# Hybrid mixer and SwiGLU layer on eight cores: the last tile's second down-projection half taken block by block, and no waits of TensorE for itself in the down projection

### Which function is being tuned?

```python
proj = einsum('bsd,dc->bsc', x, w_in)             # pooling group | u | v
pool_out = (pooled(proj[..., :512]) @ pool_w) * pool_scale
sgu_out = u * (W_s @ layer_norm(v) + b)           # causal, in chunks of 128 tokens
mix = concatenate([pool_out, sgu_out]) @ w_out
h = layer_norm(alpha * x + mix)                   # ln1, rows of 1024
x = layer_norm(alpha * h + (silu(gate) * up) @ w_down)   # gate, up = h @ w_gate_up, d_ff = 2816; ln2
```

### What was edited?

In the down projection, all chunks of a half but the first now list their four PSUM banks as written only, and no longer as read and written, so that the task does not wait for the chunk before it on the same engine. In the last tile the loop over chunks stops after the first half. The second half is done by a new function: TensorE takes all 22 matmuls of block 0, then of block 1, of block 2, and of block 3 in two quarters of 256 columns; VectorE adds, takes the statistics, applies the norm and stores each block by itself. The statistics of block 3 are taken in four pieces, two of them already after the first half, and its normalised rows are finished and stored in two halves.

```diff
@@ -172,6 +172,7 @@
         LR = 16
         lnst = sb("lnst", [128, LR, 16], F32)
         mhalf = sb("mhalf", [128, 1], F32)
+        lnz = sb("lnz", [128, 24], F32)
         xT = sb("xT", [128, 8, 512], BF16)
         gvr = sb("gvr", [128, 2, 512], F32)
         vh = sb("vh", [128, 4, 512], BF16)
@@ -652,7 +653,8 @@
                 keep(mt, j)
             bd = None
             rs = [ln_new() for _ in range(4)]
-            for c, (half, kg) in enumerate(chunks):
+            last = mt == NMT - 1
+            for c, (half, kg) in enumerate(chunks[:NG] if last else chunks):
                 issue_to(mt * NS + NJ + c + RING - 1)
                 if kg == 0:
                     bd = [bank_hold() for _ in range(4)]
@@ -667,8 +669,9 @@
                                 ins = t.matmul(ps[:, bd[b], :], lhsT=aT[:, k, b * 128:(b + 1) * 128],
                                                rhs=ring[:, s, 512 * kk:512 * kk + 512], start=(k == 0), stop=(k == NJ - 1))
                         return ins
+                    banks = [bn(b_) for b_ in bd]
                     S.task("pe", f_dn, reads=[f"ring{s}"] + [f"aT{4 * kg + kk}" for kk in range(nk)],
-                           excl=[bn(b_) for b_ in bd])
+                           writes=banks if kg else (), excl=() if kg else banks)
 
                 post = None
                 if kg == NG - 1:
@@ -685,9 +688,96 @@
                             ln_stats(rs[b], half, hr[:, hs, half * 512:(half + 1) * 512], f"h{hs}")
                             if half == 1:
                                 ln_fin(rs[b], 2)
+                        if last:
+                            hs = (mt * 4 + 3) % H_RING
+                            for q in range(2):
+                                S.task("dve", lambda v, q=q: v.bn_stats(out=lnz[:, 6 * q:6 * q + 6],
+                                                                        in_=hr[:, hs, q * 256:(q + 1) * 256]),
+                                       reads=[f"h{hs}"], writes=[f"lnz{q}"])
                 run_slot(fill[NJ + c] + [(pe, post, 0)])
                 keep(mt, NJ + c)
-            return [it_ln2(mt, b, rs[b]) for b in range(4)]
+            if not last:
+                return [it_ln2(mt, b, rs[b]) for b in range(4)]
+            ffn_end(mt, rs)
+            return []
+
+        def ffn_end(mt, rs):
+
+
+            issue_to(NMT * NS)
+            bks = [bank_hold() for _ in range(5)]
+            slots = [slot_of[mt, NJ + NG + kg] for kg in range(NG)]
+
+            def down(b, c0, c1, bk, kgs, first):
+                def f(t):
+                    for kg in kgs:
+                        for kk in range(DN_GROUPS[kg]):
+                            k = 4 * kg + kk
+                            ins = t.matmul(ps[:, bk, 0:c1 - c0], lhsT=aT[:, k, b * 128:(b + 1) * 128],
+                                           rhs=ring[:, slots[kg], 512 * kk + c0:512 * kk + c1],
+                                           start=(k == 0), stop=(k == NJ - 1))
+                    return ins
+                S.task("pe", f, reads=[f"ring{slots[kg]}" for kg in kgs] +
+                       [f"aT{4 * kg + kk}" for kg in kgs for kk in range(DN_GROUPS[kg])],
+                       writes=() if first else [bn(bk)], excl=[bn(bk)] if first else ())
+
+            def add(b, c0, c1, bk):
+                hs = (mt * 4 + b) % H_RING
+                z = hr[:, hs, 512 + c0:512 + c1]
+                S.task("dve", lambda v: v.scalar_tensor_tensor(
+                    out=z, in0=z, scalar=ALPHA, in1=ps[:, bk, 0:c1 - c0], op0=ALU.mult, op1=ALU.add),
+                    reads=[f"h{hs}"], excl=[bn(bk)], writes=[f"h{hs}"])
+                return z, f"h{hs}"
+
+            def center(r, src, name):
+                S.task("dve", lambda v: v.scalar_tensor_tensor(out=src, in0=src, scalar=lnst[:, r, 12:13], in1=g2B[:],
+                                                               op0=ALU.subtract, op1=ALU.mult),
+                       reads=[name, f"lnmv{r}", "g2B"], writes=[name])
+
+            def finish(r, gb, name, parts):
+                hs = gb % H_RING
+                for c0, c1 in parts:
+                    pn = f"{name}_{c0}"
+                    S.task("dve", lambda v, c0=c0, c1=c1: v.scalar_tensor_tensor(
+                        out=hr[:, hs, c0:c1], in0=hr[:, hs, c0:c1], scalar=lnst[:, r, 15:16], in1=b2B[:, c0:c1],
+                        op0=ALU.mult, op1=ALU.add), reads=[name, f"lnrs{r}", "b2B"], writes=[pn])
+                    out_toks.append(S.dma("sp", out_d[gb * 128:(gb + 1) * 128, c0:c1], hr[:, hs, c0:c1], reads=[pn]))
+
+            for b in range(4):
+                if b == 0:
+                    for kg in range(NG):
+                        down(b, 0, 512, bks[b], [kg], kg == 0)
+                elif b < 3:
+                    down(b, 0, 512, bks[b], range(NG), True)
+                else:
+                    down(b, 0, 256, bks[3], range(NG), True)
+                    down(b, 256, 512, bks[4], range(NG), True)
+            for b in range(3):
+                z, name = add(b, 0, 512, bks[b])
+                ln_stats(rs[b], 1, z, name)
+                ln_fin(rs[b], 2)
+                hs = (mt * 4 + b) % H_RING
+                center(rs[b], hr[:, hs, :], name)
+                if b == 2:
+                    break
+                finish(rs[b], mt * 4 + b, name, [(0, D)])
+            r, gb = rs[3], mt * 4 + 3
+            for q in range(2):
+                z3, name3 = add(3, 256 * q, 256 * q + 256, bks[3 + q])
+                S.task("dve", lambda v, q=q, z3=z3: v.bn_stats(out=lnz[:, 12 + 6 * q:18 + 6 * q], in_=z3),
+                       reads=[name3], writes=[f"lnz{2 + q}"])
+                if q == 0:
+                    finish(rs[2], mt * 4 + 2, name, [(0, D)])
+            S.task("dve", lambda v: v.bn_aggr(out=lnst[:, r, 12:14], in_=lnz[:].rearrange("p (c s) -> p c s", s=6)),
+                   reads=[f"lnz{q}" for q in range(4)], writes=[f"lnmv{r}"])
+            S.task("dve", lambda v: v.tensor_scalar(out=lnst[:, r, 14:15], in0=lnst[:, r, 13:14], scalar1=EPS,
+                                                    scalar2=None, op0=ALU.add),
+                   reads=[f"lnmv{r}"], writes=[f"lnve{r}"])
+            S.task("pool", lambda g: g.tensor_tensor(out=lnst[:, r, 15:16], in0=lnst[:, r, 14:15], in1=mhalf[:],
+                                                     op=ALU.pow),
+                   reads=[f"lnve{r}", "mhalf"], writes=[f"lnrs{r}"])
+            center(r, hr[:, gb % H_RING, :], name3)
+            finish(r, gb, name3, [(0, 512), (512, D)])
 
         prologue()
         bks = v_first()
```

### What does the profiler show before the change?

One profiled execution on the slowest core, in us unless ns is written; L12 is line 12 of the kernel. 1 busy time (PEld: TensorE's weight loads), 2 busy tenths in 40 slices (PEclk: granted clock), 3 DMA queues, 4 the chain that ended last, 5 costly groups with the idle time before them and its releaser, 6 DMA issues.

```text
span 2534.6 us, 34452 instructions; the slowest of 8 cores (2531.2 to 2534.6 us)
## 1 busy us (share of the span) xinstructions
PE 2442.0 (96%) x11578; PEld 1120.2 (44%) x11812; DVE 1496.0 (59%) x2378; ACT 455.3 (18%) x721; POOL 154.4 (6%) x289
## 2 busy tenths in 40 slices
PE   5899999999999999999999999999999999999996
PEld 2344444444444444444444444444444444444442
DVE  4662755637566474765737566475764738566453
ACT  1211221112111121221112111121121212211110
POOL 2111100000000000000000000000000000000000
PEclk8899999999999999999999999999999999999998
DMA  9689885536345363443545445363454534444362
GB/s 205 134 144 200 221 201 175 179 118 183 127 134 168 129 183 125 158 146 129 175 133 158 140 135 168 125 196 119 140 160 135 181 125 155 142 138 157 117 203 79
DMA packets 106876, 389.00 MB, mean 153 GB/s; under 512 B 12240, under 2 KB 12496, under 8 KB 104400
## 3 DMA queue, kind: packets, MB, share of 16 engines
q1 hardware_dynamic: 95760, 338.24, 40.0%
q0 software_dynamic: 10944, 48.53, 12.6%
HBM read 384.40 MB, written 50.86 MB: 172 GB/s over the span
## 4 chain that ended last, share of the span: by engine, by line
PE 92%; DMA 3%; DVE 3%; issue 2%; ACT 0%; POOL 0%; DVEq 0%; ACTq 0%; POOLq 0%; SPq 0%
PE ps L574 24%; PE ps L577 24%; PE ps L667 23%; PE ps L512 9%; PE ps L415 4%; PE ps L485 4%; PE ps L380 4%; DMA sb_ring<-w_down 1%; PE ps L549 1%; DMA sb_aT<-wpT 1%; PE ps L463 0%; DMA scr_dn<-sb_ring 0%; DVE sb_lnst L227 0%; DVE sb_hr L242 0%; DVE sb_hr L245 0%
## 5 line engine op out<-in xcount | busy, mean ns | idle before, releaser
L574 PE MATMUL ps<-sb_hT,sb_ring 128*128 128x512 bf16 x2777 | 661.6, 379 | 6.2 <-DVE sb_t1r L470 3.1
L577 PE MATMUL ps<-sb_hT,sb_ring 128*128 128x512 bf16 x2740 | 660.1, 379 | 4.0
L667 PE MATMUL ps<-sb_ring,sb_aT 128*128 128x512 bf16 x2748 | 630.1, 379 | 20.2 <-PE ps L667 2.4
L574 PEld LDWEIGHTS ps<-sb_hT,sb_ring 128*128 128x128 bf16 x2816 | 275.5, 98 | 337.2 <-issue 5.9
L667 PEld LDWEIGHTS ps<-sb_ring,sb_aT 128*128 128x128 bf16 x2816 | 265.8, 98 | 356.9 <-issue 62.1
L577 PEld LDWEIGHTS ps<-sb_hT,sb_ring 128*128 128x128 bf16 x2816 | 275.9, 98 | 333.1 <-issue 1.6
L588 DVE SCALAR_TENSOR_TENSOR sb_silr<-sb_silr,ps 128x512 f32<-128x512 f32 x352 | 241.5, 686 | 281.1 <-ACT sb_silr L586 280.0
L679 DVE SCALAR_TENSOR_TENSOR sb_hr<-sb_hr,ps 128x512 f32<-128x512 f32 x128 | 79.4, 682 | 522.2 <-PE ps L667 522.2
L586 ACT ACTIVATE sb_silr<-ps 128x512 f32<-128x512 f32 x352 | 207.6, 594 | 871.5 <-PE ps L577 687.0
L591 DVE SCALAR_TENSOR_TENSOR sb_aT<-sb_silr,ps 128x512 bf16<-128x512 f32 x352 | 242.0, 688 | 63.9 <-DVE sb_silr L588 59.7
L512 PE MATMUL ps<-sb_wout,sb_mixT 128*128 128x512 bf16 x1001 | 231.8, 382 | 7.0 <-DVE sb_mixT L494 5.7
(11 more groups left out here) (54 smaller groups left out, 1024.9 us busy)
## 6 DMA issues: line engine op xcount, KB each, us to landing
sb_ring<-scr_gu SPq DMA_DIRECT2D x319, 512.0 KB, 5.1
sb_ring<-scr_dn SPq DMA_DIRECT2D x144, 512.0 KB, 3.2
sb_hr<-x SPq DMA_DIRECT2D x64, 512.0 KB, 7.8
out<-sb_hr SPq DMA_DIRECT2D x64, 512.0 KB, 3.1
sb_ring<-w_gate_up POOLq DMA_DIRECT2D x33, 512.0 KB, 10.4
sb_xT<-xT POOLq DMA_DIRECT2D x15, 1024.0 KB, 11.6
scr_gu<-sb_ring SPq DMA_DIRECT2D x22, 512.0 KB, 9.0
sb_ring<-w_down POOLq DMA_DIRECT2D x16, 512.0 KB, 16.1
```

The lines of the kernel that those rows point to most:

```text
L574: ins = t.matmul(ps[:, bg, :], lhsT=ring[:, s, 256 * k:256 * k + 128], rhs=hT[:, k, :], start=(k == 0), stop=(k == 7))
L577: ins = t.matmul(ps[:, bu, :], lhsT=ring[:, s, 256 * k + 128:256 * k + 256], rhs=hT[:, k, :], start=(k == 0), stop=(k == 7))
L667: ins = t.matmul(ps[:, bd[b], :], lhsT=aT[:, k, b * 128:(b + 1) * 128], rhs=ring[:, s, 512 * kk:512 * kk + 512], start=(k == 0), stop=(k = ...
```

### How long did it take before?

| | before |
|---|---|
| median of 3 runs | 2539.39 us (2538.42 to 2539.64) |
| the profiled execution's own time | 2536.16 us |
| its span on the slowest core | 2534.6 us (cores: 2531.2 to 2534.6) |
| mean granted TensorE clock of that core | 0.988 |
| busy: PE, PEld, DVE, ACT, POOL | 96%, 44%, 59%, 18%, 6% |
| chain that ended last: PE, DMA, DVE, issue | 92%, 3%, 3%, 2% |
| of that: loads of w_down into the ring | 1% |

### What did the forecast say?

Where the change acts, TensorE was taken to bound the kernel, with 92% of the chain. Self-waits 28 us plus the end 14.3 us gave 42 us, so 2539.4 - 42 = 2497 us, range 2491 to 2506.

### Did it help?

Run time went down by 1.5%.

The changed kernel takes 2500.47 us (median) against 2539.39 us: a ratio of 0.9851, 95% interval 0.9835 to 0.9866, so 1.5% faster. The forecast was 2497 us with a range of 2491 to 2506. The profiled execution took 2498.49 us by its own time, its span on the slowest core is 2496.8 us, and the mean granted clock there is 0.993.

What follows compares the result with a forecast made beforehand.

Steps and rivals of the forecast that it cites:

- A wait costs 0.32 us and is met 95 times in the loops, 30 us: Down projection: each TensorE wait on its own last matmul costs 0.32 us; 95 outside the last half give 30 us.
- The row with 3.45 us that the forecast quotes: Down projection: a chunk of 16 matmuls that follows transposes was said to go through in 3.45 us.
- It is the waiting for the last matmul, not the semaphore: Down projection: the 0.32 us was charged to a wait on TensorE's own last matmul.
- The first tile swallows its six waits, 2 us: First tile: the chain stands on w_down loads, which would swallow six waits, 2 us, leaving 28 us.
- The end comes 14.3 us earlier, 27.7 us after TensorE begins the last half: Last tile's second half to the span's end: 27.7 us after the change against 42 us before, 14.3 us earlier.
- The block on VectorE: Last tile's end: about 4.5 us of VectorE per block for sum, statistics, small operations with gaps and two 1.28 us passes.
- the closing: Span's end, after VectorE's last pass: 3.4 us, put down as the store.
- TensorE could be granted a lower clock, or wait for the ring, without its pauses: Rival: lower clock overall or ring-load waits in the down projection; 4% costs 90 us, near 2590 us; slower 0.02.
- the forecast's own two terms: Whole kernel: 28 us from self-waits in the down projection plus 14.3 us from the last tile's end, 42 us.

### Why was the prediction nearly right?

The change made the kernel 1.5% faster mainly because TensorE no longer waits for its own last matmul between the chunks of the down projection. Each such wait cost 0.31 us on the path; the pitch of the tiles fell from 153.03 to 151.17 us, and 14 pitches give 26.0 of the 37.8 us by which the slowest core's span fell. With that part alone the kernel took 2507.5 us against 2539.2. The block-by-block end of the last tile gives 11.6 us; with it alone the kernel took 2526.9 us.

- *A wait costs 0.32 us and is met 95 times in the loops, 30 us.* Right in mechanism and size: 0.31 us measured, and the count of uncovered waits was read from the trace. (The row with 3.45 us that the forecast quotes is of a chunk that opens a down projection, not of one behind transposes; behind them a chunk takes 3.45 to 3.47 us, so the price stands.) The parts of the price: a matmul of 128x512 is recorded with 379 ns, but in a stream one follows the other every 3.45/16 = 0.216 us, so standing until the last is through leaves 0.163 us open, and 0.14 us of issue follow. This split is read from the rows and was not tried by itself. The Trainium skill, "TensorE: Matmul & The Clock Gate", section "Single matmul latency", gives (398 + 512)/2.4 = 379 ns for one that stands alone with the clock at 2.4 GHz. The rows of this kernel have the same (mean 379, at a granted clock of 1.00), but the ends of matmuls are modelled in the profile, so that they bear it out only in part; the 0.31 us rests on starts and pitches alone.
- *It is the waiting for the last matmul, not the semaphore.* This was only assumed in the forecast. The runs bear it out: with each chunk cut into four tasks, and 620 waits of TensorE on its own semaphore in place of the 160 before, each on a task four back, the pitch stayed 151.17 us and the time 2499.2 us.
- *The first tile swallows its six waits, 2 us.* Right on the mean, not core by core: the pitch from the first to the second tile, averaged over the eight cores, is 153.30 us before (152.98 to 154.85) and 153.34 after (151.22 to 155.31), so some cores keep the gain and others lose about as much. In the slowest core's chain that tile stands on loads of w_down (pieces of 19.2 and 16.1 us before, of 19.2 and 19.4 after), and TensorE's waits for them rose from 0.8 to 2.4 us. The slowest core after the change even came 1.36 us later to its second tile than the slowest before, but 0.9 of that is the spread of the start: it began the first tile's down projection that much later, ahead of anything that was changed. That the remaining 0.5 us are the loads was read from the traces, not tried.
- *The end comes 14.3 us earlier, 27.7 us after TensorE begins the last half.* Here the size was off: it came 30.7 us after, so 11.6 us earlier than the 42.3 of before. Two terms were too small. The block on VectorE was put at 4.5 us and takes 4.95, because the power on GpSimd takes 1.46 us beside the centring pass and VectorE waits 0.52 us for it; so the last pass ends 25.7 us into the half and not 24.2 or so. And the closing was put at 3.4 us, as a store takes to land; it takes 5.0, since GpSimd's drain of 7.77 us begins with the last block's power and ends 2.5 us after SyncE has seen the last store land. With the last power left out, the stretch from the last down projection to the end fell by 2.8 to 3.0 us, 0.5 of it ahead of the end of VectorE's last pass and 2.4 behind.
- *TensorE could be granted a lower clock, or wait for the ring, without its pauses.* It did not come: the mean granted clock is 0.993 after and 0.988 before, on the slowest cores, and all pitches from the second tile to the fifteenth are 151.17 to 151.18 us on all cores, so the ring's loads keep up.

Together: 26.0 + 13.1 (the last tile, 1.55 of it the waits of its first half) - 1.4 = 37.8 us of span, where the forecast had 42. By the forecast's own two terms: the waits gave 26.2 us for 28 (27.5 less the 1.4 of the later second tile), the end 11.6 for 14.3.

### What carries over to other kernels?

Where a scheduler marks an accumulator as read and written, look for an engine that waits for its own last instruction: in the trace it is a pause after every task of the same size, and its price is what a task takes with its pause less what it takes in a stream, here 3.76 - 3.45 = 0.31 us. A wait on an older task of the same engine was free here, so finer tasks can remove the pause as well as a dropped wait. At the end of a kernel read what comes after the last store, too: bringing the work of all engines forward shifts the end only until a closing step of another engine, here GpSimd's drain, is the last.

### What did the runs show of the hardware?

GpSimd's closing drain lasted 7.77 us in all six kernels, from its last power on, whether that came 8 us before the end of the span, 10 or 14; the other engines' drains were between 7 ns and 4.1 us. It cost nothing where something else ended later. In the three kernels with the new end and all its powers it ended 2.5 us after SyncE's drain, and the span ended with it.

The power of 128x1 on GpSimd took 0.55 us beside VectorE's statistics and 1.46 us beside its centring pass. The timeline of the kernel before shows both (the first beside statistics, which read one tile in SBUF, the second beside the centring pass, L242, which reads two):

```profile
2516.87 0.68 DVE L227 BATCH_NORM_STATS2 sb_lnst<-sb_hr 128x6 f32<-128x512 f32 x1
2517.10 0.55 POOL L237 TENSOR_TENSOR sb_lnst<-sb_lnst,sb_mhalf 128x1 f32<-128x1 f32 x1 [112.98 <-DVE sb_lnst L234]
...
2520.39 1.28 DVE L242 SCALAR_TENSOR_TENSOR sb_hr<-sb_hr,sb_lnst,sb_g2B 128x1024 f32<-128x1024 f32 x1
2520.62 1.46 POOL L237 TENSOR_TENSOR sb_lnst<-sb_lnst,sb_mhalf 128x1 f32<-128x1 f32 x1 [0.62 <-DVE sb_lnst L234]
```

The long one ends 0.41 us after the centring pass does, here (2522.08 against 2521.67) and in the kernel after (2475.65 against 2475.24), as if it began its work only then. The Trainium skill, "SBUF — State Buffer", section "SBUF: two separate sides", says that a VectorE operation with two inputs in SBUF locks the port pair that it shares with GpSimd for its whole length, against a GpSimd operation that reads SBUF. The power reads SBUF, and these rows agree with that, but no run here tried it by itself.
